# Nine slots instead of six for split weights, and low parts in another order around the output projection

### Which function is being tuned?

```python
def decoder_layer(x, ...):
    h = x @ w_in + b_in
    a, g, p = jnp.split(h, [D_CONV, 2 * D_CONV], axis=-1)
    u = a * jax.nn.sigmoid(g)
    o_conv, conv_new = conv_branch(u, ...)      # width-31 causal depthwise conv, group norm, silu
    o_pool, pool_new = pool_branch(p, ...)      # trailing means minus token, per-group linear map
    mix = jnp.concatenate([o_conv, o_pool], axis=-1) @ w_out
    x = layer_norm(DN_ALPHA * x + mix, ln1_g, ln1_b)
    x = layer_norm(DN_ALPHA * x + cross_attn(x, mem_k, mem_v, xq_w, xo_w), ln2_g, ln2_b)
    f = jnp.square(jax.nn.relu(x @ w1 + b1)) @ w2 + b2
    return layer_norm(DN_ALPHA * x + f, ln3_g, ln3_b), conv_new, pool_new
# mem_k, mem_v of the prompt: mem @ xk_w, mem @ xv_w, over 256 memory tokens
```

### What was edited?

It adds three slots for split weights. Slots 6 and 7 lie over x, the gates and the inputs of convolution and pooling, slot 8 over the convolution's sum and the group norm's tiles, which are allocated side by side for that. The slots are taken in turn of eight for the first 13 split slabs (V0.0 to E7) and then in turn of nine; the first use of slot 6 waits for the last readers of the tiles below slots 6 and 7, the first use of slot 8 for those of its own. ScalarE makes more high parts between the K blocks. VectorE makes six low parts (E0, V0.3, E1, V1.0, E2, E3) after the group norm's centring and ahead of the reciprocal, where it made one, and the 16-bit copy of the pooling part moves behind the reciprocal. The calls around the output projection and layer norm 1 name other blocks (E2, E6, E7 on VectorE for E3, E7, V1.1).

```diff
--- before.py
+++ after.py
@@ -82,6 +82,11 @@
 TURN = [n % RING for n in range(N_BEFORE_H, N_BEFORE_H + RING)] + list(KV_SLOTS)
 SLOT += [TURN[i % len(TURN)] for i in range(NSLAB - len(SLOT))]
 SPLITS = 6
+MORE_SPLITS = 3
+
+FIRST_TURN = 13
+SPLIT_SLOT = [i % (SPLITS + 2) for i in range(FIRST_TURN)]
+SPLIT_SLOT += [(8, 5, 6, 7, 0, 1, 2, 3, 4)[(i - FIRST_TURN) % (SPLITS + MORE_SPLITS)] for i in range(FIRST_TURN, len(SPLIT))]
 TAP_SLOTS = 4
 
 LAST_BY_POOL = 2
@@ -173,16 +178,20 @@
     ring = at("ring", [P, RING, SLAB], f32)
     w_high = at("w_high", [P, SPLITS, SLAB], f32r)
     w_low = at("w_low", [P, SPLITS, SLAB], f16)
+    split_7_and_8 = place[0]
     x = at("x", [P, NB, TX], f32)
+    gate = at("gate", [P, 2, TX], f32)
+    u = at("conv_in", [P, CB, U_COLS], f32)
+    pin = at("pool_in", [P, PB, P_COLS], f32)
+    split_9 = place[0]
+    conv = at("conv_sum", [P, CB, C_COLS], f32)
+    gn = at("gn_centred", [P, CB, T], f32)
+    gn_sq = at("gn_squares", [P, CB, T], f32)
+    more_high = [at(f"w_high_{i}", [P, SLAB], f32r, a) for i, a in enumerate((split_7_and_8, split_7_and_8 + 4 * SLAB, split_9))]
+    more_low = [at(f"w_low_{i}", [P, SLAB], f16, a) for i, a in enumerate((split_7_and_8 + 8 * SLAB, split_7_and_8 + 10 * SLAB, split_9 + 4 * SLAB))]
     par = at("par", [P, NPAR], f32)
     con = at("con", [P, 3 * P + CB * GROUPS_OF_CONV], f32)
     poolw = at("pool_weights", [P, PB, P], f32)
-    u = at("conv_in", [P, CB, U_COLS], f32)
-    pin = at("pool_in", [P, PB, P_COLS], f32)
-    gate = at("gate", [P, 2, TX], f32)
-    conv = at("conv_sum", [P, CB, C_COLS], f32)
-    gn = at("gn_centred", [P, CB, T], f32)
-    gn_sq = at("gn_squares", [P, CB, T], f32)
     delta = at("pool_delta", [P, PB, T], f32)
     carry = at("carry", [P, NB, T], f32)
     total = at("row_sum", [P, T], f32)
@@ -304,16 +313,24 @@
         return filled(name)
 
     def high_slot(n):
-        return w_high[:, SPLIT.index(n) % SPLITS, :]
+        slot = SPLIT_SLOT[SPLIT.index(n)]
+        return w_high[:, slot, :] if slot < SPLITS else more_high[slot - SPLITS][:]
 
     def low_slot(n):
         if n in VALUES:
             return v_low[:, VALUES.index(n) % V_LOWS, :]
-        return w_low[:, SPLIT.index(n) % SPLITS, :]
+        slot = SPLIT_SLOT[SPLIT.index(n)]
+        return w_low[:, slot, :] if slot < SPLITS else more_low[slot - SPLITS][:]
+
+    def split_before(n):
+
+        i = SPLIT.index(n)
+        same = [m for m, slot in zip(SPLIT[:i], SPLIT_SLOT) if slot == SPLIT_SLOT[i]]
+        return same[-1] if same else None
 
     def slots_free(after):
 
-        return [n for n, before in zip(SPLIT[SPLITS:], SPLIT) if before <= S_OF[after]]
+        return [n for n in SPLIT if (split_before(n) or 0) <= S_OF[after]]
 
     def mixed_at(g):
 
@@ -845,8 +862,19 @@
             for _ in range(count):
                 n = highs.pop(0)
                 act.wait_ge(*arrived(n))
-                if SPLIT.index(n) >= SPLITS:
-                    act.wait_ge(*used(SPLIT[SPLIT.index(n) - SPLITS]))
+                if split_before(n) is not None:
+                    act.wait_ge(*used(split_before(n)))
+                elif SPLIT_SLOT[SPLIT.index(n)] == SPLITS:
+
+                    act.wait_ge(sem("carry_1"), 1)
+                    act.wait_ge(sem("conv_done"), len(TAP_ORDER))
+                    act.wait_ge(sem("delta_done"), 2 * PB)
+                    act.wait_ge(sem("states_gathered"), 4)
+                elif SPLIT_SLOT[SPLIT.index(n)] == SPLITS + MORE_SPLITS - 1:
+
+                    act.wait_ge(sem("conv_mixed"), CB)
+                    act.wait_ge(sem("conv_16"), CB)
+                    act.wait_ge(sem("conv_split"), CB)
                 act.activation(high_slot(n), slab_at(n), ACT.Copy, scale=1.0 if n in VALUES else UP).then_inc(sem("w_high_done"), 1)
 
         def split_highs_after(name):
@@ -896,15 +924,13 @@
             act.activation(memr[:, 4 * h:4 * h + 4, 0], mem[:, 4 * h:4 * h + 4], ACT.Copy).then_inc(sem("mem_high"), 1)
         for j in range(NB):
             k_out_of(j)
-            if j >= 2 and j < NB - 1:
-                split_high()
+            split_high((0, 0, 1, 2, 2, 1, 1, 1)[j])
 
         act.wait_ge(*freed(f"K{NB - 1}"))
         gather("kT_out", kT[:, :, 0:MEM_OUT], NB)
         act.wait_ge(sem("states_gathered"), 5)
         act.dma_start(states_out, states[:]).then_inc(sem("states_sent"), 16)
         warm(ACT.Sqrt)
-        split_high()
         act.wait_ge(sem("gn_centred"), 2)
         for h in range(2):
             act.activation(gn_sq[:, 2 * h:2 * h + 2], gn[:, 2 * h:2 * h + 2], ACT.Square).then_inc(sem("gn_squared"), 1)
@@ -929,7 +955,7 @@
             for out, done in ((tokens_r[0][:, i, 0], "conv_high"), (conv[:, i, 0:T], "conv_mixed")):
                 act.activation(out, gn[:, i], ACT.Silu, scale=col("gn_g", i), bias=col("gn_b", i)).then_inc(sem(done), 1)
 
-        split_high()
+        split_high(2)
 
         def v_out_of(part, m):
             name = f"V{part}{m}"
@@ -939,7 +965,8 @@
         v_out_of(0, 0)
         v_out_of(0, 1)
         warm(ACT.Sqrt)
-        split_highs_after("E5")
+        split_high(2)
+        split_highs_after("E4")
 
         def early_tokens(j):
 
@@ -977,7 +1004,7 @@
                     act.activation(out, z[:, j], ACT.Identity, bias=col(f"ln{n}_b", j)).then_inc(sem(f"ln{n}_{done}"), 1)
 
         ln_squares(1, "E")
-        split_highs_after("V1.1")
+        split_highs_after("E7")
         ln_deviation(1)
         ln_high(1)
         split_highs_after("V1.2")
@@ -1201,10 +1228,11 @@
 
         lows = list(SPLIT)
 
-        def split_low(count=1):
+        def split_low(count=1, of=SPLIT):
 
             for _ in range(count):
-                n = lows.pop(0)
+                n = next(n for n in lows if n in of)
+                lows.remove(n)
                 dve.wait_ge(*high_done(n))
                 if n in VALUES:
                     i = VALUES.index(n)
@@ -1308,12 +1336,12 @@
         dve.wait_ge(sem("gn_centred"), 2)
         dve.sem_inc(*read("GM"))
         dve.sem_inc(*read("GMs"))
-        split_low()
+        for kind in (SCALED, VALUES, SCALED, VALUES, SCALED, SCALED):
+            split_low(of=kind)
+        dve.wait_ge(*freed("GV"))
+        dve.reciprocal(rstd[0:GROUPS_OF_CONV], rstd[0:GROUPS_OF_CONV]).then_inc(sem("gn_rstd"), 1)
         dve.wait_ge(sem("pools_mixed"), PB)
         float16(tokens_16[0][:, CB:NB], delta[:]).then_inc(sem("pools_16"), 1)
-        dve.wait_ge(*freed("GV"))
-        dve.reciprocal(rstd[0:GROUPS_OF_CONV], rstd[0:GROUPS_OF_CONV]).then_inc(sem("gn_rstd"), 1)
-        split_low()
         for i in range(CB):
             name, a = scaled_by(i)
             dve.wait_ge(*filled(name))
@@ -1410,10 +1438,10 @@
         dve.wait_ge(sem("carry_1"), 1)
         for j in range(FIRST_BLOCKS):
             ln_sum(1, "E", j)
-        split_lows_after("E3")
+        split_lows_after("E2")
         ln_centred_sums(1, "E")
-        split_lows_after("E7")
-        ln_split(1, lambda: split_lows_after("V1.1"))
+        split_lows_after("E6")
+        ln_split(1, lambda: split_lows_after("E7"))
         split_lows_after("V1.2")
 
         Q_SPLIT = [j for j in range(NB) if S_OF[f"Q{j}"] not in PLAIN]
```

### What does the profiler show before the change?

How to read it: one execution, slowest core, us unless ns; L and a number is a source line. 1 busy time by engine, 2 the same in 40 slices (tenths; PEclk the granted TensorE clock), 3 DMA queues, 4 the chain that set the end, 5 groups by cost and what they waited for, 6 DMA issues and landing times. The chain is left out here.

```text
span 276.5 us, 5475 instructions; the slowest of 8 cores (274.7 to 276.5 us)
## 1 busy us (share of the span) xinstructions
PE 254.3 (92%) x2033; PEld 232.4 (84%) x2033; DVE 216.2 (78%) x438; ACT 163.9 (59%) x326; POOL 52.5 (19%) x98
## 2 busy tenths in 40 slices
PE   6799999999999996999999999999899499999970
PEld 5699998888779984996599899989898399999970
DVE  0149999998196999868747998797988989995955
ACT  0224442335796853976837595687878756676422
POOL 0016700000210303400123850121111000000323
PEclk9999999999999999999999999999999869999995
DMA  6999999853968660999759998799999999950002
GB/s 143 265 327 333 333 337 306 269 160 100 303 215 224 216 225 0 303 280 342 241 172 318 319 344 292 197 301 330 309 316 336 306 270 302 337 198 0 4 0 78
DMA packets 19242, 66.71 MB, mean 241 GB/s; under 512 B 2152, under 2 KB 3816, under 8 KB 18832
## 3 DMA queue, kind: packets, MB, share of 16 engines
q1 hardware_dynamic: 19072, 66.05, 75.6%
q10 hardware_dynamic: 144, 0.32, 0.3%
HBM read 65.37 MB, written 0.99 MB: 240 GB/s over the span
## 5 line engine op out<-in xcount | busy, mean ns | idle before, releaser
L1215 DVE SCALAR_TENSOR_TENSOR w_low<-ring,w_high 128x1024 f16<-128x1024 f32 x58 | 71.0, 1249 | 6.5 <-ACT w_high L850 6.3
L850 ACT ACTIVATE w_high<-ring 128x1024 fp32r<-128x1024 f32 x66 | 67.4, 1049 | 14.6 <-PE bank L510 8.4
L506 PE MATMUL bank<-hidden,w_high 128*128 128x264 f32 x256 | 38.6, 301 | 3.9 <-DVE hidden L1522 3.5
L506 PE MATMUL bank<-tokens_b,w_high 128*128 128x264 f32 x240 | 38.6, 298 | 3.1 <-DVE tokens_b L1404 2.5
L506 PEld LDWEIGHTS bank<-hidden,w_high 128*128 128x128 f32 x256 | 34.2, 198 | 4.8 <-DVE hidden L1522 4.0
L1256 DVE SCALAR_TENSOR_TENSOR conv_sum<-conv_in,par,conv_sum 128x162 f32<-128x162 f32 x99 | 35.9, 422 | 0.5
L506 PEld LDWEIGHTS bank<-tokens_b,w_high 128*128 128x128 f32 x240 | 31.7, 189 | 4.2 <-issue 4.1
L433 PE MATMUL bank<-x,ring 128*128 128x162 f32 (+1 forms) x192 | 31.2, 328 | 3.3 <-DMA ring<-slabs_in 3.3
L433 PEld LDWEIGHTS bank<-x,ring 128*128 128x128 f32 x192 | 30.1, 214 | 4.5 <-DMA x<-xT_in 2.0
L444 PE MATMUL bank<-mem,ring 128*128 128x256 f32 x128 | 27.8, 379 | 0.0
L444 PEld LDWEIGHTS bank<-mem,ring 128*128 128x128 f32 x128 | 24.3, 190 | 3.3
(11 more groups left out here) (165 smaller groups left out, 437.7 us busy)
## 6 DMA issues: line engine op xcount, KB each, us to landing
ring<-slabs_in SPq DMA_DIRECT2D x91, 512.0 KB, 9.0
kT<-slabs_in SPq DMA_DIRECT2D x10, 512.0 KB, 7.6
v<-slabs_in SPq DMA_DIRECT2D x10, 512.0 KB, 7.4
late_slabs<-slabs_in SPq DMA_DIRECT2D x4, 512.0 KB, 5.4
mem<-memT_in SPq DMA_DIRECT2D x1, 1024.0 KB, 13.7
sample_k<-dec_k_in SPq DMA_DIRECT2D x1, 1024.0 KB, 7.3
sample_v<-dec_v_in SPq DMA_DIRECT2D x1, 1024.0 KB, 9.8
yT_res<-z SPq DMA_DIRECT2D x4, 132.0 KB, 1.9
```

The source lines that it names most:

```text
L506: return pe.matmul(ps(name)[:, 0:2 * T], block_of(high_slot(n), k % NB), t[0][:, k].rearrange("p s n -> p (s n)"), start=start, stop=stop)
L850: act.activation(high_slot(n), slab_at(n), ACT.Copy, scale=1.0 if n in VALUES else UP).then_inc(sem("w_high_done"), 1)
L1215: stt(low_slot(n), slab_at(n), UP, high_slot(n).bitcast(f32), ALU.mult, ALU.subtract)\
```

### How long did it take before?

| | |
|---|---|
| time, median of 3 | 278.38 us |
| the profiled execution: its time, the span of its slowest core | 278.29 us, 276.5 us |
| TensorE matmuls | 254.3 us busy, 92% |
| VectorE | 216.2 us, 78% |
| ScalarE | 163.9 us, 59% |
| low parts of scaled slabs (L1215), x58 from the ring | 71.0 us, 1249 ns each |
| high parts (L850), x66 from the ring | 67.4 us, 1049 ns each |
| 16 DMA engines on the weights' queue | 75.6% |

### What did the forecast say?

The tensor engine, 92% busy, was taken to carry the span, so time could come back only from its gaps: 278.4 - 2.2 (layer norm 1) - 1.6 (feed-forward part) = 274.6 us, range 272.0 to 277.4 in 8 of 10 cases.

### Did it help?

The edit cost 5.4% of the run time.

The changed kernel took 293.83 us (median of 4 runs, 293.23 to 294.29) against 278.85 us before: a ratio of 1.0536, 95% interval 1.05 to 1.0572, so 15 us slower where 3.8 us less was forecast.

A forecast was written before the change was run, and what follows sets the result against it.

The forecast's parts named there:

- the transfers are worth nothing: Transfers start some microseconds earlier as low parts free the ring; no listed TensorE wait is on one, so 0 us gained.
- Layer norm 1: Before VectorE's centring, three low parts instead of five in the chain: 2.4 us off a 2.5 us wait, taken as 2.2.
- No cost ahead of the group norm: Six low parts (7.3 us) before the reciprocal are covered by 6.7 us idle and the one already there: no cost.
- The named risk: Six low parts wait for high parts or value buffers; reciprocal 3 to 4 us late, TensorE runs dry: about 280 us.
- Feed-forward part: VectorE bounds it; three slabs more lead remove holds of TensorE by late low parts, most hidden-layer wait stays: 1.6 us gained.
- The reason given for the gain: In the feed-forward part, VectorE idles 1.44 of 5 us because a late low part had held TensorE up.

### Why was the prediction wrong?

The forecast was 274.6 us with a range of 272.0 to 277.4; the kernel took 293.83 us, against 278.85 us before.

**The cause.** ScalarE and VectorE run one program each, in its order. ScalarE makes the high part of a weight slab and VectorE the low part, in split calls that take as many slabs as there are free slots for at that point. Three slots more made these calls reach up to three slabs further, to slabs whose 512 KB had not landed, and they stand ahead of work that TensorE needs. ScalarE stood 7.7 us in front of XO0 (the first slab of the attention's output weights) before it could turn to the finished queries. Ahead of the squares of layer norm 2 it waited 11.2 us for six slabs of the first feed-forward matrix (H4 to H11), where the kernel before had three slabs fewer and waited 1.1 us. TensorE waited 7.7 and 5.9 us and ran at granted clocks down to 0.50 after the first wait. With all nine slots kept and only the calls from XO0 on put back to their old reach, the kernel took 275.91 us beside 293.98 us for the changed one on the same chip: 18.1 us, the whole loss and more. By where the traces of these two part, about 10 us of it come from the place ahead of the queries and 7 to 8 us from the one ahead of layer norm 2. In traces from a second chip, holding the calls back only ahead of the queries took the first wait away and left the second (3.3 us), and holding back only the calls for the H slabs left the first (7.4 us) and took the second away.

The Trainium skill says of these engines, in "PSUM — Partial Sum Buffer", section "Engine vs sequencer instructions", that "ScalarE/VectorE/GpSimdE queues are strict FIFO". The trace agrees: the halves of the first queries were read 0.96 us after the high part that had waited 7.7 us ahead of them, and nothing on ScalarE overtook it.

**The step that failed** was the sentence that the transfers are worth nothing, since no wait of TensorE was on one. The waits that it looked at were an extract: the whole list of the kernel before has 3.3 us on slabs of w_in, at the start, where the change alters nothing. But even for the rest it was a statement about the kernel before. There, the split calls were held by slots, later than the transfers (the longest wait of a high part for a transfer was 1.1 us), and the slot count hid the next limit. A change that takes away the first limit has to be read against the second: how far ahead of the calls the slabs land. That was in the trace of before. Its DMA engines rested from 104 to 110 us (share 0.00), and SyncE issued no slab between about 97 and 109 us, when it waited to issue the sample's keys and values; behind these stood XO0:

```profile
105.00:110.00 5.00, 3.36 (x15) 2.40 (x13) 4.96 (x7) 0.54 (x2) 2.45 (x2) 1.00 0.00 0
...
108.39 0.33 SPq L353 DMA_DIRECT2D sample_k<-dec_k_in  x1
...
109.23 12.70 SPq L350 DMA_DIRECT2D ring<-slabs_in  x8
```

The split call ahead of the queries is the one that now takes XO0. Loading XO0 to XO2 ahead of the sample, with the splits where the change had put them, on the second chip, did away with the wait at the first attention score, which shows that there the late transfer and not the early split is at fault. For the H slabs ahead of layer norm 2 no run moved the transfers; that ScalarE's waits there end with transfers is what the trace shows.

**Layer norm 1: right.** The forecast took 2.2 us off TensorE's wait of 2.5 us by taking two low parts out of the chain. The first low part of the tokens came 2.4 us earlier in the changed kernel (107.98 for 110.36 us) and the wait fell to 0.4 us. With both stalls cured the kernel is 0.9% faster than before (ratio 0.991), about 2.5 us. It does not simply keep what it gained here: counted from the group norm's reciprocal it is 2.6 us ahead at the tokens after layer norm 1, 1.3 us at those after layer norm 2, where TensorE waits 1.9 us for the squares and not 0.5, and 1.9 us when TensorE restarts after the hidden layer, by one trace of each.

**No cost ahead of the group norm: right.** Six low parts stand ahead of the reciprocal and it started at 76.69 for 76.50 us. The named risk, this reciprocal 3 to 4 us late, did not come about; the loss came from a place the forecast had not looked at. Its price of about 280 us doesn't add up either: 2.2 us lost and 1.5 us more on 274.6 us make 278.3 us.

**Feed-forward part: wrong.** The forecast was 1.6 us from holds that vanish. In the changed kernel TensorE's waits for low parts of weights did vanish (1.4 us to none), but the wait for the hidden layer rose from 3.5 to 6.9 us. From the first tokens after layer norm 2 (158.88 and 174.93 us) to TensorE's restart after the hidden layer (219.87 and 235.25 us) the changed kernel took 60.3 us and the one before 61.0 us. The kernel with its calls from XO0 on put back took 60.3 us too, with the two kinds of wait as long as before the change (1.4 and 3.5 us), so that the further reach in this part gave nothing. The reason given for the gain was wrong as well: VectorE was said to be idle 1.44 us because a late low part had held TensorE up. In the changed kernel nothing holds TensorE up there, and VectorE is idle the same 1.44 us, until ScalarE has written the tile `half`. TensorE runs further ahead only to wait longer at the end.

### What carries over to other kernels?

When a buffer count that paces an in-order engine is raised, list for each call which items it newly takes and when their data lands; a wait for data that isn't there yet blocks everything behind it, on that engine and on those that follow it. Cap the reach of such calls by the arrival of the data as well as by free buffers, or put them behind the work that the slowest engine waits for. Look at the issuing queue too: one load that waits for a buffer holds back all loads behind it whose buffers are free, and an idle stretch of the DMA engines is where this can be seen.

### What did the runs show that was not expected?

- A pause makes itself longer. After the 7.7 us wait the first four matmuls of the score took 2.05 us, at a granted clock of 0.50 in that stretch, and 1.02 us at 1.00 in the kernel before. The shift between the traces over the first stall was 10 us (from 2.4 us ahead to 7.7 us behind), 2.4 us more than the wait; how much of these 2.4 us is the clock's was not measured by itself.
- The first stall did not have to be waited out: XO0's slot had been free for some 14 us when XO0 was asked for, and the DMA engines moved next to nothing meanwhile (share 0.01 over 13 us).
